# Token-major projections in pairs of chunks, memory values ahead of the second feed-forward, values by head

### What is the reference?

```python
# first block
q, k, v, f_logit, g_b, g_c, hc, gate_conv, gate_attn = split(h @ w_in)
p = softmax(q k^T * scale + c_q - c_k, causal)             # 8 heads of 64
yb = einsum("bhqk,bkhd->bqhd", p, v)
...
x = x + rmsnorm(swiglu(rmsnorm(x), w_gate_up, w_down))
# second block
x = x + 0.5 * swiglu_2(rms_norm(x, norm_ffn1), ffn1_w1, ffn1_w3, ffn1_w2)
rq, rk, rv, rg, dq, dk, dvv = split(rms_norm(x, norm_mix) @ w_in_2)
# retention(rq, rk, rv); diff_attention(rms_norm(dq), rms_norm(dk), dvv); @ w_out_2
kv = (rms_norm(mem) @ mem_w_kv).reshape(b, 256, 2, 4, 256)
k = rms_norm(kv[:, :, 0]); v = kv[:, :, 1]                 # memory keys and values
# memory_attention(rms_norm(x), k, v); then a third swiglu and the last norm
```

### What does the change do?

Two chunks of a token-major projection become a pair. Each chunk now holds half of the rows of the weights (512 of 1024) and 512 columns instead of all rows and 256 columns. `up_tok(c, ..., half)` multiplies each token group by one chunk, with 512 moving columns, into a bank of its own, so that a pair holds both banks; a new semaphore `tokens_done` tells when the first token group is finished. The eight pairs are V, two of MEMK, two of MEMV, DK, DV and RV. All four chunks of the memory's values now stand ahead of the second feed-forward. What reads the results works by token group instead of by column half. In the first block's attention, each head's values are 64 columns wide and go to their own 64 partitions of the accumulator, where before 128 columns of two heads were used and half of the result was left unread.

```diff
-FFN = [32, 68, 128]
-MEMV = [65, 66, 67, 101]
+FFN = [32, 69, 128]
+MEMV = 65
...
+TOKEN_PAIRS = [V, MEMK, MEMK + 2, MEMV, MEMV + 2, DK, DV, RV]
...
-through_banks(MEMV[:3], 1)
-through_banks(MEMV[3:], 1)
+through_banks(range(MEMV, MEMV + 4))
...
-AFTER_FFN[MEMV[0]] = AFTER_FFN[MEMV[1]] = 0
-AFTER_FFN[MEMV[3]] = AFTER_FFN[DQ] = 1
+AFTER_FFN[MEMV] = AFTER_FFN[MEMV + 1] = 0
+AFTER_FFN[DQ] = AFTER_FFN[DQ + 1] = 1
...
+        def token_result(engine, c, t):
+            if t == 0:
+                engine.wait_ge(tokens_done, TOKEN_PAIRS.index(c) + 1)
+            else:
+                engine.wait_ge(used, c + 2)
+            return bank[UP + BANK[c + t]]
...
+            def token_pair(c, w, col):
+                for i in range(2):
+                    rows(c + i, w, 512 * i, 4, col, 512, slot(c + i))
...
-            def up_tok(c, hi, lo, ready=None):
-                up_bank(c)
-                wh = w_hi[:, c % RING, :].rearrange("p (k n) -> p k n", k=KD)
-                wl = w_lo[:, c % RING, :].rearrange("p (k n) -> p k n", k=KD)
+            def up_tok(c, hi, lo, half, ready=None):
+                cc = c + half
+                pe.wait_ge(lo_done, cc + 1)
+                wh = w_hi[:, cc % RING, :].rearrange("p (k n) -> p k n", k=4)
+                wl = w_lo[:, cc % RING, :].rearrange("p (k n) -> p k n", k=4)
                 for t in range(2):
-                    for k in range(KD):
+                    if half == 0:
+                        up_bank_free(c + t)
+                    xs = slice(t * P, t * P + P)
+                    for k in range(4):
+                        kk = 4 * half + k
                         if ready is not None and t == 0:
-                            pe.wait_ge(ready, k + 1)
-                        xs = slice(t * P, t * P + P)
-                        mm = three(pair[UP + BANK[c]][:, t, :], hi[:, k, xs], lo[:, k, xs],
-                                   wh[:, k, :], wl[:, k, :], k == 0, k == KD - 1)
+                            pe.wait_ge(ready, kk + 1)
+                        mm = three(bank[UP + BANK[c + t]], hi[:, kk, xs], lo[:, kk, xs], wh[:, k, :], wl[:, k, :],
+                                   kk == 0, kk == KD - 1)
+                    if half and t == 0:
+                        mm.then_inc(tokens_done, 1)
                 mm.then_inc(used, 1)
...
             for b in range(4):
-                for par_ in range(2):
-                    m = 2 * b + par_
-                    pe.matmul(pair[ACC + b][:, par_, :], v_tok[:, 0, b * P:b * P + P], p_T0[:, m, :],
+                own = [slice(64 * i, 64 * i + 64) for i in range(2)]
+                vs = [slice(b * P + 64 * i, b * P + 64 * i + 64) for i in range(2)]
+                for i in range(2):
+                    pe.matmul(pair[ACC + b][own[i], 0, :], v_tok[:, 0, vs[i]], p_T0[:, 2 * b + i, :],
                               start=True, stop=False)
-                    mm = pe.matmul(pair[ACC + b][:, par_, P:T], v_tok[:, 1, b * P:b * P + P], p_T1[:, m, :],
+                for i in range(2):
+                    mm = pe.matmul(pair[ACC + b][own[i], 0, P:T], v_tok[:, 1, vs[i]], p_T1[:, 2 * b + i, :],
                                    start=False, stop=True)
                 mm.then_inc(pv_done, 1)
...
-            up_tok(MEMK, mix_hi, mix_lo, mem_lo_done)
+            up_tok(MEMK, mix_hi, mix_lo, 0, mem_lo_done)
             sums(2)
-            for j in range(1, 4):
-                up_tok(MEMK + j, mix_hi, mix_lo)
+            up_tok(MEMK, mix_hi, mix_lo, 1, mem_lo_done)
+            tokens(MEMK + 2, mix_hi, mix_lo)
...
-            up_tok(MEMV[0], mix_hi, mix_lo)
+            up_tok(MEMV, mix_hi, mix_lo, 0)
+            up_tok(MEMV, mix_hi, mix_lo, 1)
             sums(4)
-            for j in range(1, 3):
-                up_tok(MEMV[j], mix_hi, mix_lo)
-
-            feed_forward(1, 3, 5, (MEMV[1], MEMV[2]))
-            up_tok(MEMV[3], mix_hi, mix_lo)
+            tokens(MEMV + 2, mix_hi, mix_lo)
+
+            feed_forward(1, 3, 5, (MEMV + 2, MEMV + 3))
...
-            up_tok(DK + 1, act_hi, act_lo)
+            up_tok(DK, act_hi, act_lo, 1)
...
+            up_tok(DV, act_hi, act_lo, 0)
             turn_diff_keys(0)
-            up_tok(DV, act_hi, act_lo)
+            up_tok(DV, act_hi, act_lo, 1)
             turn_diff_keys(1)
-            up_tok(DV + 1, act_hi, act_lo)
```

ScalarE and VectorE around the second feed-forward:

```diff
+            memory_values(0, 0)
+            memory_values(0, 1)
             deviation(4)
             hi(68)
-            memory_values(0)
-            memory_values(1)
             hi(69)
+            memory_values(1, 0)
+            memory_values(1, 1)
+            hi(70)
             gained_and_squares(G_FFN1, 8, FFN[0] + FFN_CHUNKS)
-            memory_values(2)
-            hi(70)
+            hi(71)
             deviation(5, ACC)
             warm(ACT.Silu)
-            hi(71)
+            hi(72)
...
             post_and_gained(G_FFN_POST, 4, 8, G_FFN1, 3)
             lo(69)
             lo(70)
+            lo(71)
             gate_sum(FFN[1] + 1)
             factor(5, rs)
-            lo(71)
+            lo(72)
```

More of the change, by code:

```diff
@@ L43 @@
 BANK, BEFORE, FREED, AFTER_FFN = {}, {}, {}, {}
-BY_ACT = {V, V + 1, *range(OUT1, OUT1 + 4), *range(MEMK, MEMK + 4), *MEMV, DQ, DQ + 1, RV, RV + 1, DV, DV + 1,
-          *range(MEMQ, MEMQ + 4)}
+BY_ACT = {V, V + 1, *range(OUT1, OUT1 + 4), *range(MEMK, MEMK + 4), *range(MEMV, MEMV + 4), DQ, DQ + 1, RV, RV + 1,
+          DV, DV + 1, *range(MEMQ, MEMQ + 4)}
+TOKEN_PAIRS = [V, MEMK, MEMK + 2, MEMV, MEMV + 2, DK, DV, RV]
 def through_banks(chunks, first=0):
@@ L161, in build @@
         alibi, decay = table[:, 0:4, :], table[:, 4:8, :]
-        k_sq = [gate[:, 4 + 2 * j:6 + 2 * j, :] for j in range(2)]
-        k_n = [gate[:, 2 * j:2 * j + 2, :] for j in range(2)]
+        k_sq = [gate[:, 4 + 2 * t:6 + 2 * t, :].rearrange("p a b -> p (a b)") for t in range(2)]
+        k_n = [gate[:, 2 * t:2 * t + 2, :].rearrange("p a b -> p (a b)") for t in range(2)]
         rq_T, rk_T = gate[:, 8:12, :], gate[:, 12:16, :]
@@ L215, in build @@
         hi_done, lo_done, used = sem("hi_done"), sem("lo_done"), sem("used")
+        tokens_done = sem("tokens_done")
         up_free, up_free_act = sem("up_free"), sem("up_free_act")
@@ L341, in _ @@
             parameters(sp)
-            wholes(K + 1, w_in, 256 * 3, 3)
+            wholes(K + 1, w_in, 256 * 3, 1)
+            token_pair(V, w_in, 1024)
             wholes(GB, w_in, 1544, 14)
@@ L346, in _ @@
             wholes(OUT1, a["w_out"][0], 0, 4)
-            wholes(MEMK, a["mem_w_kv_2"][0], 0, 4)
+            token_pair(MEMK, a["mem_w_kv_2"][0], 0)
+            token_pair(MEMK + 2, a["mem_w_kv_2"][0], 512)
             feed_forward(FFN[0], a["w_gate_up"][0], 0, a["w_gate_up"][0], HID, a["w_down"][0])
-            wholes(MEMV[0], a["mem_w_kv_2"][0], D, 3)
+            token_pair(MEMV, a["mem_w_kv_2"][0], D)
+            token_pair(MEMV + 2, a["mem_w_kv_2"][0], D + 512)
             feed_forward(FFN[1], a["ffn1_w1_2"][0], 0, a["ffn1_w3_2"][0], 0, a["ffn1_w2_2"][0])
-            wholes(MEMV[3], a["mem_w_kv_2"][0], D + 3 * 256, 1)
             for c, col in ((DQ, 2048), (DK, 2560), (DV, 3072), (RQ, 0), (RK, 512), (RV, 1024), (RG, 1536)):
-                wholes(c, w_in2, col, 2)
+                if c in TOKEN_PAIRS:
+                    token_pair(c, w_in2, col)
+                else:
+                    wholes(c, w_in2, col, 2)
             for j in range(4):
@@ L378, in up_bank, with up_bank_free @@
                 pe.wait_ge(lo_done, c + 1)
+                up_bank_free(c)
+            def up_bank_free(c):
                 if c in AFTER_FFN:
@@ L407, in up, with tokens @@
                 up_product(pair[UP + BANK[c]], c % RING, hi, lo, ready, base)
-            def up_tok(c, hi, lo, ready=None):
-                up_bank(c)
-                wh = w_hi[:, c % RING, :].rearrange("p (k n) -> p k n", k=KD)
-                wl = w_lo[:, c % RING, :].rearrange("p (k n) -> p k n", k=KD)
-                for t in range(2):
-                    for k in range(KD):
-                        if ready is not None and t == 0:
-                            pe.wait_ge(ready, k + 1)
-                        xs = slice(t * P, t * P + P)
-                        mm = three(pair[UP + BANK[c]][:, t, :], hi[:, k, xs], lo[:, k, xs],
-                                   wh[:, k, :], wl[:, k, :], k == 0, k == KD - 1)
+            def up_tok(c, hi, lo, half, ready=None):
[3 more added lines that the diff above has]
+                wl = w_lo[:, cc % RING, :].rearrange("p (k n) -> p k n", k=4)
+                for t in range(2):
+                    if half == 0:
[3 more added lines that the diff above has]
+                        kk = 4 * half + k
+                        if ready is not None and t == 0:
+                            pe.wait_ge(ready, kk + 1)
[3 more added lines that the diff above has]
+                        mm.then_inc(tokens_done, 1)
                 mm.then_inc(used, 1)
```

(130 more changed lines are left out.)

### Where does the old version spend its time?

The page is one execution under the profiler, slowest core; times in us unless marked ns, Lnnn a source line. Parts: engine busy times, 40 slices in busy tenths (PEclk is TensorE's granted clock), DMA queues, the critical chain, the costliest instruction groups (busy, mean ns, idle before and its releaser), DMA issues.

```text
span 1030.6 us, 17304 instructions
## 1 busy us (share of the span) xinstructions
PE 998.6 (97%) x7210; PEld 941.5 (91%) x7210; DVE 725.5 (70%) x681; ACT 491.6 (48%) x623; POOL 111.1 (11%) x87
## 2 busy tenths in 40 slices
PE   7999999998999999979999999999999999999996
PEld 7999999997899999969999999999999979999996
DVE  6657857778777776687767678676684586777775
ACT  5444564554443433654343435464854564343433
POOL 4000000854000000610000003000030020000000
PEclk9999999999999999999999999999999999999998
DMA  9755464634645455535555554643445244556541
GB/s 265 226 163 165 136 234 142 206 101 161 207 163 203 166 201 176 192 123 164 203 179 190 191 186 151 205 127 121 173 158 175 88 162 164 203 163 203 167 158 42
DMA packets 138158, 175.34 MB, mean 170 GB/s; under 512 B 3994, under 2 KB 123004, under 8 KB 137980
## 3 DMA queue, kind: packets, MB, share of 16 engines
q1 hardware_dynamic: 136012, 171.24, 50.8%
q10 hardware_dynamic: 2096, 3.38, 1.0%
HBM read 173.56 MB, written 1.05 MB: 169 GB/s over the span
## 4 chain that ended last, share of the span: by engine, by line
PE 79%; DVE 12%; ACT 3%; issue 2%; POOL 1%; DMA 1%; SPq 0%; ACTq 0%; DVEq 0%; POOLq 0%
PE up_banks L501 10%; PE gate_banks L501 9%; PE up_banks L372 8%; PE up_banks L373 7%; PE up_banks L374 7%; PE bank L372 7%; PE bank L374 7%; PE bank L373 7%; PE up_banks L506 5%; PE gate_banks L506 5%; DVE w_lo L1468 3%; DVE act_both L1481 3%; ACT w_hi L943 2%; DVE x_T L1595 1%; DVE gate L1554 1%
## 5 line engine op out<-in xcount | busy, mean ns | idle before, releaser
L1474 DVE TENSOR_TENSOR w_lo<-stage,w_hi 128x2048 fp32r<-128x2048 f32 x81 | 185.5, 2290 | 96.5 <-ACT w_hi L950 96.5
L1468 DVE TENSOR_TENSOR w_lo<-stage,w_hi 128x2048 fp32r<-128x2048 f32 x79 | 184.1, 2337 | 83.8 <-ACT w_hi L943 83.6
L943 ACT ACTIVATE w_hi<-stage 128x2048 fp32r<-128x2048 f32 x79 | 150.6, 1910 | 61.4 <-PE up_banks L374 44.6
L372 PE MATMUL up_banks<-act_both,w_hi 128*128 128x256 f32 x544 | 157.5, 290 | 4.9 <-DVE act_both L1481 4.4
L950 ACT ACTIVATE w_hi<-stage 128x2048 fp32r<-128x2048 f32 x81 | 153.6, 1904 | 4.7 <-PE bank L374 4.6
L373 PE MATMUL up_banks<-act_both,w_hi 128*128 128x256 f32 x544 | 154.5, 284 | 0.0
L374 PE MATMUL up_banks<-act_both,w_lo 128*128 128x256 f32 x544 | 154.3, 284 | 0.0
L501 PE MATMUL gate_banks<-act_both,w_hi 128*128 128x512 f32 x528 | 136.2, 394 | 5.2 <-DVE act_both L1481 5.1
L372 PE MATMUL bank<-ffn_hi,w_hi 128*128 128x256 f32 x480 | 136.2, 284 | 3.9 <-issue 2.3
L373 PE MATMUL bank<-ffn_lo,w_hi 128*128 128x256 f32 x480 | 135.8, 283 | 0.0
L374 PE MATMUL bank<-ffn_hi,w_lo 128*128 128x256 f32 x480 | 135.8, 283 | 0.0
(11 more groups left out here) (347 smaller groups left out, 1836.3 us busy)
## 6 DMA issues: line engine op xcount, KB each, us to landing
stage<-in_ffn_w SPq DMA_DIRECT2D x66, 1024.0 KB, 5.3
stage<-in_w_in SPq DMA_DIRECT2D x33, 1024.0 KB, 5.3
stage<-in_w_gate_up SPq DMA_DIRECT2D x22, 1024.0 KB, 5.1
stage<-in_w_down SPq DMA_DIRECT2D x11, 1024.0 KB, 5.0
stage<-in_w_out SPq DMA_DIRECT2D x8, 1024.0 KB, 5.2
stage<-in_mem_w_kv SPq DMA_DIRECT2D x8, 1024.0 KB, 5.4
stage<-in_w_branch SPq DMA_DIRECT2D x4, 1024.0 KB, 5.1
stage<-in_mem_w_q SPq DMA_DIRECT2D x4, 1024.0 KB, 5.4
```

The costliest lines, as they stand in the source:

```text
L372: pe.matmul(dst, w, x, start=first, stop=False, skip_group_check=not group)
L943: act.activation(w_hi[:, place, :], stage[:, place, :], copy).then_inc(hi_done, 1)
L1468: dve.tensor_tensor(w_lo[:, place, :], stage[:, place, :], w_hi[:, place, :].bitcast(F32), ALU.subtract).then_inc(lo_done, 1)
L1474: dve.tensor_tensor(w_lo[:, place, :], stage[:, place, :], w_hi[:, place, :].bitcast(F32), ALU.subtract).then_inc(lo_done, 1)
```

### How long did it take before?

| | |
|---|---|
| time, median of 3 runs | 1031.93 us (1031.76 to 1032.42) |
| the profiled execution: time, span | 1032.45 us, 1030.6 us |
| busy: PE / DVE / ACT / POOL | 998.6 / 725.5 / 491.6 / 111.1 us |
| share of the span: PE / DVE / ACT / POOL | 97% / 70% / 48% / 11% |
| granted TensorE clock, mean | 0.994 |
| HBM read | 173.56 MB, 169 GB/s over the span |

### Faster or slower?

The kernel now needs 1.7% more time.

The changed kernel takes 1049.36 us (median of 4 runs, 1047.72 to 1049.59) beside 1032.16 us for the kernel before on the same chip: 17.2 us slower, a ratio of 1.0166 with a 95% interval of 1.0153 to 1.0178. The span of the profiled execution went from 1030.6 to 1047.5 us.

A forecast was written before the change was run, and what follows sets the result against it. The prediction took TensorE, busy for 97% of the span, to bound the kernel. Its terms, -2 - 4 + 9.5 - 2 + 2, summed to about +3.5 us, so 1035.5 us, between 1028 and 1041.

The forecast's parts named there:

- the late split: Ahead of the second feed-forward: chunk 69 split only behind the activations' low parts, 2.3 us more, with the gate product waiting.
- the delay ahead of the second feed-forward: Second feed-forward's up product starts near 459 us instead of 449.5, 9 to 10 us later; entered as +9.5 us.
- The last low part of the activations: Ahead of the second feed-forward: put at 450.5 us instead of 447.2, after ScalarE's four copies and extra high part.
- the pairs' savings: Eight pairs, each 11.0 us instead of 11.5: 3.8 us, about 2 where TensorE is not waiting; entered as -2 us.
- The values by head: First block's attention: values may overlap in the array's two halves, halving a stage of 8 us; -4 us.
- The return behind the second feed-forward: Behind the second feed-forward: one memory chunk (5.8 us) gone, but low parts wanted at once; only some 2 us back.
- The wait for the differential keys: Differential attention: the key pair must be read before the value pair may start, 2 us of waiting.
- The strongest way to the other side: VectorE and GpSimd catch up ahead of the second feed-forward, only 3 us lost there, kernel 1029 us; faster had 0.22.

### Why was the prediction wrong?

It had the direction and the main place of the loss, missed a second place, and was 14 us short in size: 1035.5 us forecast, 1049.4 measured.

**The main cause of the measured outcome** is the order of work ahead of the second feed-forward: TensorE stood idle for 13.9 us, until VectorE had split chunk 69, the weights of the next gate product, behind all the low parts of the activations. With nothing changed but that this split comes first, the kernel took 1041.2 us instead of 1049.4, and its excess over the kernel before fell from 17.2 to 9.9 us. Also in the kernel before, with only the fourth chunk of memory values moved ahead of the second feed-forward, the late split was 4.4 of the 6.8 us that the move cost (1038.1 us, and 1033.8 with the split first). Before the change, these weights were split at 429.55, while GpSimd worked on the norm, and the gate product ran along with the activations from 439.26 on.

**The step that failed** is the size of the delay ahead of the second feed-forward. The prediction let the up product start near 459 us instead of 449.5, 9 to 10 us later. The mechanism was right, the late split included, but the product started at 466.0, 16.5 us later; from the end of the first feed-forward to the end of the second, the kernel lost 15.0 us. Two things were mis-sized in it:

- The last low part of the activations was put at 450.5 and came at 455.5. Half of the 5 us is ScalarE: its copies and its extra high part were to end near 444 (442 and 1.9 us), but the last copy began at 443.97, since TensorE finished the fourth chunk only at 443.9, and the activations began at 446.35. The other half is the four pairs of activation blocks, which were left some 6.5 us. They took 9.2 us, since ScalarE, VectorE and GpSimd pass each block on; before, the same work, from 436.06 to 447.3, took 11.2. A step that engines pass around is sized by its whole length in the trace, not by the busy time of one of them.
- The clock was left out. After the idle 13.9 us, the gate product took 8.2 us at a granted clock of 0.69, instead of 5.6. With 108 useless matmuls in the wait it took 5.9 us with its sum, at a clock of 1.00, and the kernel was 2.2 us faster for them. This is what the Trainium skill says in "TensorE: Matmul & The Clock Gate", Part 1, the HAM clock gate: the array runs at either 1.2 or 2.4 GHz, the throttled state is the default, and activity releases it. By that rule the filled wait should run the product at full speed, and the trace agrees (1.00, 5.9 us).

Of the 15.0 us, 7.5 are gone when chunk 69 is split first, and 3.0 more when the norm's sum, its deviation and the high parts of the activations also go ahead of the copies of the memory values. The last 4.5 us are the move's own and not the pairs': single chunks, with the same chunk moved and chunk 69 split first, lose the same 4.5 us there.

**The first feed-forward was left out.** The prediction counted all but 2 us of the pairs' savings as covered by waits, and saw no loss here. But the kernel was 3.2 us ahead at 194 us and 0.8 us behind when the first feed-forward's up product began (234.92 beside 234.13): 4.0 us lost. ScalarE, in its fixed order, read the first memory keys ahead of the deviation of the first norm, and a pair delivers them only in its second half; the deviation came at 208.2 us, 6 us behind its sum. Some 1.6 us of this are a clock of 0.64 in the matmuls that the key read waited for. With the deviation first, the kernel took 1044.9 us, 3.7 us less by its excess.

**The values by head: right mechanism, size 4 us, measured 2.4.** The stage of attention in the first block that multiplies the probabilities by the values was to be halved from 8 us. It took 5.2 us before (132.05 to 137.21) and 2.75 after (131.27 to 134.02). It did halve, as forecast from the logits that share the array. But the busy times of its two groups of matmuls, 4.8 and 3.1 us, were added up, and they overlap: 5.2 us is all that there was. The Trainium skill, in "TensorE: Matmul & The Clock Gate", Part 3, packing small matmuls, has matmuls on different column tiles of the array run at the same time; the trace agrees, with 2.5 us for 16 matmuls of 64 output columns where 16 of 128 took 4.8.

**The pairs' saving was right where TensorE is busy.** A pair was to take 11.0 us instead of 11.5; the first took 10.9 (42.79 to 53.70).

**The return behind the second feed-forward was right:** 2 us forecast for the chunk that is gone there; with only that chunk moved, the stretch is 2.1 us shorter. **The wait for the differential keys was priced too low:** 2 us forecast, 3.0 waited, and the half product behind it took 7.1 us at a granted clock of 0.76 instead of 5.5. So the stretch from the end of the second feed-forward to the third is 1.4 us longer in the changed kernel, and 2.1 us shorter with the move alone. The 3.5 us between them are put down to the pairs; no run takes them apart.

Read from single executions of the two kernels, the parts add up to the measured 17.2 us: -3.2 up to 194 us, +4.0 to the first feed-forward, +15.0 around the second, -2.1 for the chunk that is gone behind it and +3.5 with the pairs in the second block. Each is uncertain by 1 to 1.6 us.

The strongest way to the other side was that VectorE and GpSimd catch up ahead of the second feed-forward and only 3 us are lost there. This did not come about: VectorE, its residual begun at 438.04, then stood 3.36 us waiting for ScalarE, which copied memory values and made a high part first. With the split and the norm's work put first again, the kernel took 1038.9 us, and from the end of the first feed-forward to that of the second it was still 4.5 us longer.

What stays open: how much of the 7.6 us that remain with the split and the norm's work put first goes when the copies of the memory values also give way to the high parts of the next feed-forward's weights. That was not tried; that the residual began some 6 us late there, and that VectorE waited 1.19 us for a high part behind the activations, is only read from the timeline.

### What carries over to other kernels?

Where a tuned kernel has engines that work in a fixed order, a moved block of work is priced by what each engine now does ahead of the thing that the critical chain wants next: here a split of 2.3 us behind the wrong neighbour was worth 7.3 us, while all that the change had saved by 194 us was 3.2. Merging two results into one double-width product halves the instructions but delivers even the first result only in the second half, so a reader that stands ahead of urgent work holds it up: 3.7 us at the first norm. And an idle stretch of TensorE is priced together with the product behind it, which may run at the lower clock.

### What did the runs show of the hardware?

Adding 13 us of matmuls that nobody reads, in a wait of 13.9 us, made the kernel 2.2 us faster: the product behind the wait ran at a granted clock of 1.00 instead of 0.69. A wait of 5.8 us was already enough to lower the clock: the product behind it took 8.6 us at 0.66. The kernel before has waits of 1.3, 1.0 and 1.1 us at the same place, with matmuls between them, and its granted clock stayed at 1.00 there (438.6 to 449.5 us). But with the chunk moved and its split put early, the up product, behind waits of 0.8, 0.2 and 2.4 us, began at the lower clock (0.67 from 452.6 to 457.8 us), and with pairs and the norm's work first it did so behind one of 2.1 us (0.65 from 455.3 to 460.0 us).
